# Gate logits from raw tokens at the start of a hybrid decoder layer, in four column strips

### What is the reference?

```python
def mixer_in(x, pos, g_pre, w_in):
    z = rms_norm(x, g_pre) @ w_in
    u = z[..., :CONV_CH] * jax.nn.sigmoid(z[..., CONV_CH:c0])
    q = rope(z[..., c0:c1].reshape(B, T, N_HEADS, HEAD_DIM), pos).reshape(B, T, N_KV, GQA_R, HEAD_DIM)
    kv = z[..., c1:c2].reshape(B, T, 6, N_KV, HEAD_DIM)
    gates = jax.nn.sigmoid(z[..., c2:].astype(jnp.float32)).reshape(B, T, 3, N_KV, GQA_R)
...
def gate_combine(g, o_c, o_s, o_w):
    return g[:, :, 0, ..., None] * o_c + g[:, :, 1, ..., None] * o_s + g[:, :, 2, ..., None] * o_w
```

### What does the change do?

The gate weights are loaded at the beginning and scaled by the norm's gains on GpSimd (wgs, with eight zero columns behind them so that a slice of 32 columns can be taken). Behind the fourth k tile of the first block, sixteen plain fp32 products with the raw tokens are issued: k tiles 0 to 3, then 4 to 7, each of the four in a column strip of 32 of its own, so that PSUM holds four partial sums of the gates on partitions 0, 32, 64 and 96 onward. ScalarE copies them into gT, GpSimd multiplies by 1/rms, and behind group 5 a product of gT with a selector of 0 and 1 (gsel, made from the identity by VectorE) sums the strips and puts tokens on partitions. ScalarE takes the sigmoid there. The 48 products, the sigmoid on 24 partitions, the turn and the two copies behind the eighteenth group are gone; the transfers of the sample's keys wait for the eighteenth group in place of the gates.

```diff
@@ sync: key windows of the sample
-            sp.wait_ge(s_gmm, 1)
+            sp.wait_ge(s_grp, N_Z)
             key_window(0)
@@ gpsimd
+            pool.memset(wgs[:, KT * 24:KT * 24 + 8], 0.0).then_inc(s_wgs, 1)
+            pool.wait_ge(s_wg, 16)
+            pool.tensor_tensor(wgs[:, 0:KT * 24].rearrange("p (k c) -> p k c", k=KT),
+                               wg[:, :].rearrange("p (k c) -> p k c", k=KT),
+                               vec[:, V_GPRE:V_GPRE + KT].unsqueeze(2).broadcast_to([P, KT, 24]), ALU.mult)\
+                .then_inc(s_wgs, 1)
             pool.wait_ge(s_idx, 2)
             gather(0)
             gather(1)
-            pool.wait_ge(s_wg, 16)
-            pool.tensor_copy(wgH[:, :], wg[:, :]).then_inc(s_wgs, 1)
-            pool.wait_ge(s_wgs, 1)
-            pool.tensor_tensor(wgL[:, :], wg[:, :], wgH[:, :].bitcast(F32), ALU.subtract).then_inc(s_wgs, 1)
-            pool.wait_ge(s_gmm, 1)
+            pool.wait_ge(s_gt, 1)
+            pool.wait_ge(s_rinv, 1)
+            pool.tensor_tensor(gT[:, :], gT[:, :], rb[:, :], ALU.mult).then_inc(s_gts, 1)
+            pool.wait_ge(s_grp, N_Z)
@@ scalar
             act.dma_start(C(C_CI, 2), A["consts"][:, C_CI:C_CI + 2]).then_inc(s_pt, 16)
+            act.dma_start(wg[:, :], A["wgate"]).then_inc(s_wg, 16)
             load_table(ACT.Sqrt)
...
             for k in range(4, KT):
                 act.activation(first_w[:, k * 2 * P:(k + 1) * 2 * P], wraw[0][:, k * 2 * P:(k + 1) * 2 * P], ACT.Copy,
                                scale=vec[:, V_GPRE + k:V_GPRE + k + 1]).then_inc(s_gwa, 1)
+            act.wait_ge(s_gmm, 1)
+            act.activation(gT[:, :].rearrange("p (a b) -> p a b", a=2), PA[:, :, 0:HT], ACT.Copy).then_inc(s_gt, 1)
             block_hi(B_IN + 1)
             for k in range(KT):
                 act.wait_ge(s_nt, k + 1)
...
-            act.dma_start(wg[:, :], A["wgate"]).then_inc(s_wg, 16)
...
+                    if n == 6:
+                        act.wait_ge(s_gtt, 1)
+                        act.activation(gtok[:, 0:QT, :], PS[:, 0, 0:96].rearrange("p (t j) -> p t j", t=QT),
+                                       ACT.Sigmoid).then_inc(s_gtk, 1)
+                        act.activation(gtok[0:NS, QT, :], PS[0:NS, 0, 96:120], ACT.Sigmoid).then_inc(s_gtk, 1)
...
-            act.wait_ge(s_gmm, 1)
-            act.activation(gT[:, :].rearrange("p (a b) -> p a b", a=2), PA[0:24, :, 0:HT], ACT.Sigmoid)\
-                .then_inc(s_gt, 1)
@@ vector
             dve.tensor_copy(maskb[:, :], C(C_MASK, P)).then_inc(s_initd, 1)
+            dve.tensor_reduce(gsel[:, :], ident[:, :].rearrange("p (j n) -> p n j", j=4)[:, 0:24, :], AX.X, ALU.add)\
+                .then_inc(s_gsel, 1)
...
-            dve.wait_ge(s_gtt, 1)
-            dve.tensor_copy(gtok[:, 0:QT, :], PS[:, 0, 0:96].rearrange("p (t j) -> p t j", t=QT)).then_inc(s_gtk, 1)
-            dve.tensor_copy(gtok[0:NS, QT, :], PS[0:NS, 0, 96:120]).then_inc(s_gtk, 1)
+            dve.wait_ge(s_gtk, 2)
@@ tensor
+            GATES_BEHIND = 3
+            def gates():
+                for i in range(4):
+                    pe.wait_ge(s_x[i], 16)
+                for k0 in (0, 4):
+                    for hf in range(2):
+                        for j in range(4):
+                            k = k0 + j
+                            mm = pe.matmul(PA[32 * j:32 * j + 32, hf, 0:HT], wgs[:, k * 24:k * 24 + 32],
+                                           xT[:, k, hf * HT:(hf + 1) * HT], start=(k0 == 0), stop=(k0 == 4),
+                                           skip_group_check=True)
+                mm.then_inc(s_gmm, 1)
+
+            def turn_gates():
+                pe.wait_ge(s_gts, 1)
+                pe.wait_ge(s_gsel, 1)
+                pe.wait_ge(s_u, 3)
+                for t in range(QT):
+                    pe.matmul(PS[:, 0, t * 24:(t + 1) * 24], gT[:, t * P:(t + 1) * P], gsel[:, :],
+                              start=True, stop=True)
+                pe.matmul(PS[0:NS, 0, 96:120], gT[:, TP:T], gsel[:, :], start=True, stop=True).then_inc(s_gtt, 1)
...
                     if k == KT - 1:
                         mm.then_inc(s_grp, 1)
+                if k == GATES_BEHIND:
+                    pe.wait_ge(s_wgs, 2)
+                    gates()
             pe.wait_ge(s_split, SPLITS(B_IN + 1))
             pe.wait_ge(s_std, 1)
+            pe.wait_ge(s_gt, 1)
             first_groups((B_IN + 1) % 2, 0)
...
                 group(b % 2, c, PZ[n % 2], actH, actL)
+                if n == 5:
+                    turn_gates()
...
-            pe.wait_ge(s_wgs, 2)
-            pe.wait_ge(s_z, 9)
-            for hf in range(2):
-                for k in range(KT):
-                    for i, (W_, X_) in enumerate(((wgH, actH), (wgH, actL), (wgL, actH))):
-                        mm = pe.matmul(PA[0:24, hf, 0:HT], W_[:, k * 24:(k + 1) * 24],
-                                       X_[k][:, hf * HT:(hf + 1) * HT],
-                                       start=(k == 0 and i == 0), stop=(k == KT - 1 and i == 2))
-            mm.then_inc(s_gmm, 1)
             rot(9, 6)
-            pe.wait_ge(s_gt, 1)
-            pe.wait_ge(s_tokA, 6)
-            pe.wait_ge(s_tokD, 6)
-            for t in range(QT):
-                pe.transpose(PS[:, 0, t * 24:(t + 1) * 24], gT[:, t * P:(t + 1) * P], ident[0:24, 0:24])
-            pe.transpose(PS[0:NS, 0, 96:120], gT[:, TP:T], ident[0:24, 0:24]).then_inc(s_gtt, 1)
...
             turn(0, 1)
-            pe.wait_ge(s_gtk, 2)
+            pe.wait_ge(s_tokA, 6)
+            pe.wait_ge(s_tokD, 6)
             pe.wait_ge(s_hg, 1)
```

More of the change, by code:

```diff
@@ L186, in hymba_step @@
                   ("t1", [P, T], F32), ("t2", [P, T], F32), ("kf0", [P, T], F32), ("kf1", [P, T], F32),
-                  ("ktok", [P, 4, QT + 1, P], F32), ("gT", [24, T], F32),
-                  ("wg", [P, KT * 24], F32), ("wgH", [P, KT * 24], F32R), ("wgL", [P, KT * 24], F32R),
+                  ("ktok", [P, 4, QT + 1, P], F32), ("gT", [P, T], F32),
+                  ("wg", [P, KT * 24], F32), ("wgs", [P, KT * 24 + 8], F32), ("gsel", [P, 24], F32),
                   ("XP", [P, 2, 8, 68], F32)]
@@ L221, in hymba_step @@
         (uP, yC, qT, kT, knew, vtok, gtok) = (out[n] for n, _, _ in mixer)
-        (sg, zr0, zr1, zr2, t1, t2, kf0, kf1, ktok, gT, wg, wgH, wgL, XP) = (out[n] for n, _, _ in inproj)
+        (sg, zr0, zr1, zr2, t1, t2, kf0, kf1, ktok, gT, wg, wgs, gsel, XP) = (out[n] for n, _, _ in inproj)
         zr, kf = [zr0, zr1, zr2], [kf0, kf1]
@@ L271, in hymba_step @@
         s_raw = [sem(f"block_loaded{i}") for i in range(2)]
-        s_whi, s_split, s_wgs = sem("block_hi"), sem("block_split"), sem("wg_split")
+        s_whi, s_split, s_wgs = sem("block_hi"), sem("block_split"), sem("wg_scaled")
         s_init, s_initd, s_idx = sem("pool_init"), sem("dve_init"), sem("idx_ready")
         s_grp = sem("group_done")
-        s_gmm = sem("gates_done")
+        s_gmm, s_gsel = sem("gates_done"), sem("gate_selector")
         s_ahi = sem("block_hi_by_scalar")
@@ L282, in hymba_step @@
         s_tok, s_tokA, s_tokD, s_kzc = sem("tok_done"), sem("tok_evac_act"), sem("tok_evac_dve"), sem("kz_copied")
-        s_gt, s_gtt, s_gtk = sem("gates_sig"), sem("gates_turned"), sem("gates_ready")
+        s_gt, s_gts, s_gtt, s_gtk = sem("gates_copied"), sem("gates_scaled"), sem("gates_turned"), sem("gates_ready")
         s_out = sem("stores_done")
@@ L1639, in turn_tok @@
                     pe.wait_ge(s_tokD, c)
+                else:
+                    pe.wait_ge(s_gtk, 2)
                 for t in range(QT):
```

### Where does the old version spend its time?

One profiled execution on the slowest core, in us unless ns is written; L12 is line 12 of the kernel. 1 busy time (PEld: TensorE's weight loads), 2 busy tenths in 40 slices (PEclk: granted clock), 3 DMA queues, 4 the chain that ended last, 5 costly groups with the idle time before them and its releaser, 6 DMA issues.

```text
span 768.6 us, 14880 instructions
## 1 busy us (share of the span) xinstructions
PE 742.2 (97%) x6211; PEld 697.7 (91%) x6211; DVE 468.6 (61%) x689; ACT 249.6 (32%) x453; POOL 316.3 (41%) x130
## 2 busy tenths in 40 slices
PE   8999999999999898999999999999999999999993
PEld 7999999988798756689999999999999999999992
DVE  5999978787759778832395334800035867633136
ACT  6422532234557687743333121200002121210021
POOL 1100000123201300004417486786686786786674
PEclk9999999999999999999999999999999999999997
DMA  9532330366633951101413223243213223223103
GB/s 360 179 112 104 133 103 16 118 198 186 239 124 103 311 17 55 56 1 57 138 55 137 82 83 110 91 182 109 104 59 111 67 97 109 71 94 109 55 1 111
DMA packets 25042, 85.51 MB, mean 111 GB/s; under 512 B 7216, under 2 KB 12896, under 8 KB 17760
## 3 DMA queue, kind: packets, MB, share of 16 engines
q1 hardware_dynamic: 17760, 62.13, 24.5%
q0 software_dynamic: 3456, 16.78, 6.5%
q10 hardware_dynamic: 3776, 5.89, 2.1%
HBM read 80.51 MB, written 8.47 MB: 116 GB/s over the span
## 4 chain that ended last, share of the span: by engine, by line
PE 89%; DVE 5%; ACT 3%; issue 1%; DMA 1%; SPq 0%; DVEq 0%; ACTq 0%
PE PA L1551 28%; PE PB L1551 28%; PE PB L1874 5%; PE PB L1562 2%; PE PA L1562 2%; PE PR L1977 2%; PE PR L1726 2%; PE PS L1747 1%; PE PS L2014 1%; PE PA L1929 1%; DMA wraw<-wblk_dram 1%; PE PS L1951 1%; PE PA L1711 1%; PE PR L1653 1%; DVE smx L1357 1%
## 5 line engine op out<-in xcount | busy, mean ns | idle before, releaser
L434 POOL TENSOR_TENSOR wH<-wraw,zero 128x2048 fp32r<-128x2048 f32 x29 | 105.3, 3632 | 110.5 <-PE PB L1551 87.0
L437 POOL TENSOR_TENSOR wL<-wraw,wH 128x2048 fp32r<-128x2048 f32 x29 | 139.6, 4813 | 2.3
L1453 DVE TENSOR_TENSOR hL<-h,hH 128x520 f32 (+1 forms) x32 | 64.6, 2022 | 47.1 <-ACT hH L898 47.1
L896 ACT ACTIVATE h<-rl 128x520 f32<-128x520 f32 x32 | 20.4, 638 | 209.3 <-DVE rl L1448 208.6
L1014 DVE SCALAR_TENSOR_TENSOR yC<-uP,vec,yC 128x512 f32<-128x512 f32 (+1 forms) x135 | 84.3, 683 | 0.1
L1551 PE MATMUL PA<-hL,wH 128*128 128x260 f32 x240 | 67.7, 282 | 0.0
L1551 PE MATMUL PB<-hL,wH 128*128 128x260 f32 x240 | 67.7, 282 | 0.0
L1551 PE MATMUL PA<-hH,wL 128*128 128x260 f32 x240 | 67.7, 282 | 0.0
L1551 PE MATMUL PA<-hH,wH 128*128 128x260 f32 x240 | 67.7, 282 | 0.0
L1551 PE MATMUL PB<-hH,wL 128*128 128x260 f32 x240 | 67.7, 282 | 0.0
L1551 PE MATMUL PB<-hH,wH 128*128 128x260 f32 x240 | 67.7, 282 | 0.0
(11 more groups left out here) (517 smaller groups left out, 2320.0 us busy)
## 6 DMA issues: line engine op xcount, KB each, us to landing
wraw<-wblk_dram SPq DMA_DIRECT2D x46, 1024.0 KB, 4.8
xT<-x_fm_dram SPq DMA_DIRECT2D x4, 520.0 KB, 5.3
xT<-x_fm_dram SPq DMA_DIRECT2D x1, 2080.0 KB, 12.7
y_fm_dram<-xT SPq DMA_DIRECT2D x8, 260.0 KB
rkw<-cwk_dram SPq DMA_DIRECT2D x8, 256.0 KB, 2.9
s_win_dram<-cwk_dram ACTq DMA_DIRECT2D x1, 2044.0 KB
s_win_dram<-cwv_dram ACTq DMA_DIRECT2D x1, 2044.0 KB
p_rows_dram<-ktok ACTq DMA_DIRECT2D x4, 256.0 KB, 2.7
```

The source lines that it names most:

```text
L434: pool.tensor_tensor(wH[1 - s][:, :], wraw[s][:, :], zero[:, :].broadcast_to([P, BW]), ALU.add)\
L437: pool.tensor_tensor(wL[1 - s][:, :], wraw[s][:, :], wH[1 - s][:, :].bitcast(F32), ALU.subtract)\
L896: act.activation(h2[c % 2][:, :], rl[c % 2][:, :], ACT.Square).then_inc(s_h2, 1)
L1453: dve.tensor_tensor(lo, h2[c % 2][:, :], hi.bitcast(F32), ALU.subtract).then_inc(s_hl, 1)
```

### How fast was the old version?

| what | value |
| --- | --- |
| time, median of 3 runs | 769.76 us (768.67 to 771.92) |
| span of the profiled execution | 768.6 us, 14880 instructions |
| TensorE busy | 742.2 us, 97% |
| VectorE busy | 468.6 us, 61% |
| ScalarE busy | 249.6 us, 32% |
| GpSimd busy | 316.3 us, 41% |
| chain that ended last | TensorE 89%, VectorE 5%, ScalarE 3% |
| granted TensorE clock | 1.00 in every stretch up to 200 us, 0.99 behind it |

### Faster or slower?

Run time went up by 0.86%.

The changed kernel took 775.78 us (median of 4, 774.88 to 778.85) beside 769.75 us before: slower by 6.0 us, a ratio of 1.0086 with a 95% interval of 1.0071 to 1.0101. The time lay in the stated range, 2.4 us above the stated 773.4. Timed once more, it had a ratio of 1.0095 (1.0070 to 1.0121). A ratio is not exactly the quotient of the two medians beside it; by the first ratio the loss is 6.6 us.

What follows compares the result with a forecast made beforehand. The prediction took TensorE, busy 97% of the span, as the bound and summed two places on it: +6.6 and +1.1 at the beginning, -4.1 at the end, +3.6 us, giving 773.4 us, range 769.3 to 777.5.

Steps and rivals of the forecast that it cites:

- ScalarE's order makes VectorE's chain of normed tiles 6.8 us late: At the beginning: ScalarE waits for the strip products before rounding the second weight block and normed tiles, delaying VectorE 6.8 us.
- Four strips run at once, 1.75 us: Behind the first block's fourth k tile: sixteen strip products assumed four at a time, 1.75 us instead of 7.0.
- TensorE is 6.6 us late at group 4: At the beginning: late normed tiles and VectorE's reduction, less slack, reach TensorE at group 4 as about +6.6 us.
- VectorE's new reduction: At the beginning: VectorE's added reduction was to add 0.2 us to the delay of the normed tiles.
- 0.6 of slack: Before group 4: the split it needs ends at 36.9, TensorE arrives about 37.5, leaving 0.6 us of slack.
- The turn with the selector costs 1.1 us: The turn with the selector adds ten TensorE passes at 0.11 us each: +1.1 us.
- Of the stretch behind the eighteenth group 4.1 us come back: At the end: gate products and turn go, but the rotation waits and VectorE's taps and biases limit: -4.1 us.
- The rival named ahead: VectorE's slack makes up the late normed tiles; only strips and turn, 2.9 us, against 5.2 returned: 767.5 us; no separate chance.

### Why was the prediction right in direction and 2.4 us short?

The main cause: ScalarE takes its instructions in order, and the copy of the strips (the four partial sums of the gates), for which it stood 7.12 us waiting for TensorE until 21.3 us, was put ahead of the rounding of the weights and of the normed tiles that TensorE's next block needs. With that copy alone moved behind four normed tiles, the kernel took 769.50 us instead of 775.78, level with the 769.46 of the kernel before; but five of its ten executions lie near 768.2 and four near 773.4 us, and the median lies between them. The cleaner comparison keeps a later loss of TensorE's clock out of both kernels, by filling two waits of TensorE behind the eighteenth group with products of constants that nothing uses. The ratio to the kernel before is then 1.0071 with the copy ahead and 0.9995 with it behind: 0.0076 of 769.3 us, 5.8 us (5.3 by the medians), for the place of one instruction. The prediction had named this mechanism and most of its price.

Point by point:

- ScalarE's order makes VectorE's chain of normed tiles 6.8 us late: right. The first low part began at 24.24 us instead of 17.51, 6.7 us late. With the strips issued behind the first k tile instead of the fourth it began at 18.98, so the delay follows the strips.
- Four strips run at once, 1.75 us: right. The sixteen products took 1.97 us.
- TensorE is 6.6 us late at group 4, the first group of the third weight block: too small; it was 8.0 us (45.89 against 37.91). Its own terms (6.8 for the late tiles, 0.2 for VectorE's new reduction, 0.6 of slack) give 6.4 and not 6.6, and the slack is read too small: group 4 began at 37.91 and not at 37.5, 1.0 us behind the end of the split. The prediction moved the dates of the kernel before and kept its durations. Two of them changed. TensorE stood still for 3.0 us before its second block of weights and the clock was granted at half from 30.5 to 37.3 us, so that block ended at about 45.7. And GpSimd's multiplication of the gates by 1/rms (38.56 to 39.88) fell into VectorE's multiplication of the first tile of the convolution's gate, which took 2.33 us, and so delayed VectorE's next split; with GpSimd's moved away it took 0.70. Each limit stands close behind the other. With GpSimd's multiplication later, half clock still held group 4 back to 44.69; with the gap filled by products of constants, it waited for the split until 45.14; in an execution of the changed kernel (with only the late waits filled) in which half clock ended at 35.5, it waited for the split until 45.54. With both removed, group 4 began at 43.95, 6.0 us late (5.7 counted from the start of the first block), which is what the late tiles cost by themselves. These are places in single traces. The times don't resolve them: with both removed two of four executions, at mean clocks of 0.990 and 0.992, had spans of 771.6 and 772.2 us, and the changed kernel as it is had 771.3 and 772.7, at 0.990, in two of six. With ScalarE's copy alone moved, VectorE's multiplication still took 2.32 us and cost group 4 nothing, for the split ended at 38.85 and TensorE came at 40.34.
- The turn with the selector costs 1.1 us: right, 1.04 us (57.47 to 58.51).
- Of the stretch behind the eighteenth group 4.1 us come back, because a rotation must wait for VectorE and VectorE's biases come late: right. The wait was 0.88 us, the second one, for the bias and the Gelu behind it, 1.06 us; in the trace of the changed kernel 4.6 us came back, and the kernel before with its gates left out, and these two waits filled, was 4.3 us faster.
- What the sum lacked altogether: a loss of clock behind the eighteenth group. Without the 48 products the waits of 0.88 and 1.06 us stand among products of 66 and 64 columns, and in some executions the granted clock falls to half there for some 10 us, worth 5 us (with the copy moved, spans of 771.5 us beside 766.3). Filling the two waits ended it: none of eleven executions came above 768.8 us, where four of ten had come to 771.5 us. In the changed kernel, timed the second time, it is worth 1.8 us by the ratios with and without the filling (1.0095 and 1.0071), whose intervals overlap.

The ledger from the ratios of the second timing: the gates left out, with the late waits filled (0.9944), -4.3; strips, turn and multiplication with the copy out of the way (from 0.9944 to 0.9995) +3.9; the copy's place (to 1.0071) +5.8; the late clock loss (to 1.0095) +1.8. These are steps from one ratio to the next, so that they add up to +7.2 us is no test of them, and by the intervals each is uncertain by 1 to 2 us. The prediction had -4.1, and +7.7 for the second and third term together, which were 9.7; for the fourth it had nothing. In the first timing (1.0086, +6.6 us) the late loss is worth only 1.2 us by the same reckoning: one of its four spans, 777.0 us, stands apart from 773.1 to 774.1. Both misses went the same way; the range held the median with 1.7 us to spare because it was wide, not because the sum had allowed for the clock.

The rival named ahead, that VectorE would make up for the late tiles, did not happen: from 38 to 50 us VectorE was busy for 11.8 us of 12, and behind the eighteenth group TensorE was 9.1 us late, the 8.0 us and the turn's 1.0.

That the place of the copy matters through the order alone is shown; how often an execution loses its clock is only counted in 4 to 11 executions a kernel, and what decides it within one kernel, and which of the two late waits brings it on, stays open.

### What carries over to other kernels?

When work moves to an idle stretch of one engine, read the queue of every engine that has to touch its result: an instruction that waits, put ahead of work that others need, delays all of it, and moving it back by a few places can be the whole difference (here 5.8 us, and with two more moves of order 766.1 us, below both kernels). When shifting dates along a trace, check which durations hang on the neighbours: a gap that opens on TensorE, and a GpSimd operation that comes to lie beside a VectorE one. Work taken out of TensorE between short products is not only time won: look at the waits that it covered, and at the granted clock of several executions, not of one.

### What did the runs show of the hardware that was not expected?

- TensorE's clock fell to half within a single wait of 2.99 us, 2.1 us behind its beginning, and came back at 37.3 us, after 5.9 us of products at half clock. The Trainium skill, "TensorE: Matmul & The Clock Gate", section "What's actually happening", says "the default state is throttled, and activity releases the throttle"; the traces agree.
- The clock also fell while TensorE was busy: in another execution 0.5 us behind the end of that wait (near 32.2 us), in another kernel 1.0 us behind the end of a wait of 2.12 us (near 46.1 us), and among short products 1.5 us behind the end of a wait of 1.05 us (near 145.2 us), the last in some executions and not in others of the same kernel.
- Filling one gap moved the loss: with products of constants in the first gap TensorE came early to the next wait and lost the clock there (0.57 from 46 to 50 us); the kernel took 779.18 us, of which a part belongs to a second loss behind the eighteenth group.
- VectorE's 128x520 multiplication took 2.33 us beside GpSimd's of 1.32 us and 0.70 us without it, 1.63 us more. The Trainium skill, "SBUF — State Buffer", section "SBUF: two separate sides", says that a VectorE operation with two inputs in SBUF and a GpSimd operation that reads SBUF share a pair of ports, which the one that starts first holds for its whole instruction while the other stands. The trace agrees in that one of them stood; it differs in which, as VectorE began first by the profile (38.12 us, GpSimd 38.56) and was the one that took longer. What the further 0.3 us are was not tried.
